# Hybrid retention and differential-attention step: attention bodies turned by one weight unit, GpSimd's list rearranged, and x times sigmoid(x) as one ScalarE operation

## The chip, the cores and the metric

The kernel runs on one core of a Trainium2 chip. Five engines work side by side, each with its own list of instructions: TensorE (PE, its weight loads are PEld), VectorE (DVE), ScalarE (ACT), GpSimd (POOL) and SyncE (SP), which here only issues transfers. They meet through semaphores: an instruction waits until a counter has reached a number. The metric is the device time of one execution in microseconds.

## The reference

Two layers of an encoder trunk for 512 new frames (the prompt) and 32 further frames (the sample) with caches. All of it is float32. Per layer:

```python
h = rmsnorm(x, p['norm1_g'])
q_r, k_r, v_r, g_r, q_d, k_d, v_d, ga, gb = split(h @ p['w_in'])
# retention: 4 heads, rope on q_r and k_r, decayed scores, recurrent state
ret = rmsnorm(o_r, p['ret_norm_g']).reshape(B, L, RET_V) * silu(g_r)
# differential attention: 8 heads, rmsnorm and partial rope on q_d, k_d, two softmaxes
a = softmax(s[0]) - lam * softmax(s[1])
dif = (rmsnorm(a @ v_d, p['diff_norm_g']) * (1.0 - lam_init)).reshape(B, L, DIFF_W)
y = sigmoid(ga) * (ret @ p['w_branch_a']) + sigmoid(gb) * (dif @ p['w_branch_b'])
x = x + y @ p['w_out']
u = rmsnorm(x, p['norm2_g']) @ p['w_up']         # then a 3-tap causal convolution c over rows
a, g = split(c)
x = x + (silu(g) * a) @ p['w_down']
```

Also returned are the new keys and values, the retention states and the last two rows of u.

## The kernel before

The 544 rows lie as columns: `x` is 8 chunks (KC) of 128 features by 544 rows. To multiply float32 with float32 precision, every factor is split in a rounded part and a remainder (`hl1[:, c, 0]` and `hl1[:, c, 1]`, `whi` and `wlo`), and each product is three matmuls: high by high, high by low, low by high. The weights are cut into units of 8 chunks by 256 columns. A unit is loaded to `raw` (two slots) by SP, rounded to `whi` by ScalarE in two halves (`hi`, L1007, two activations) and its remainder formed by GpSimd in two halves (`lo`, L490). SP loads a unit into a slot once `lo` of the unit two before is done, and PE starts a unit when its `lo` is done (semaphore `w_ready`).

A layer is a list of phases, `ORDER`. Every engine has one program that follows it, and a semaphore's due number is counted from it. Nothing is scheduled by a planner: the order of each engine is the order of its code.

- S: the mean of squares of x per row. ScalarE squares (`norm_chunk`, L1031), VectorE adds the squares (`norm_sum`, L1499), PE sums over partitions (`stats`, L616), VectorE and GpSimd form the reciprocal root `rs1`. Only eviction needs `rs1`, so matmuls may run on the unscaled `hl1`.
- D, four bodies of two attention heads: units q, k, v and the merge gate ga. `n_unit` makes five row tiles of q, k, v (four of 128 rows, one of 32, L641 to L650). ScalarE evicts each tile. VectorE normalises and rotates q and k (L1577 to L1599); PE transposes them (`feature_transposes`, L669; for q after the second tile of v). In the attention loop of ten steps PE makes scores (L730), VectorE their maxima, ScalarE exponentials, VectorE the weighted difference (`combine`, L1654), PE turns it (L746) and multiplies by v (L765, L774). Between these, 24 of the gate unit's 32 chunks of three matmuls are dealt out (`gate_chunks`, `GATE_SHARE`, L790 to L792).
- R, two bodies of two retention heads: units qk, v, gate per head. At a head's end ScalarE copies the state out, waits for `rsr` (a mean by VectorE, a root by GpSimd, a product by VectorE) and scales five tiles of the output (L1271); then it rounds the next unit's weights.
- M: merge gates, branch projections and the output projection, 16 units; the branch operands are transposed, scaled and split meanwhile (`ret_chunk`, `ret_lo`, `dif_chunk`, `scale_dif`).
- F and G: the feed-forward layer in two halves of 11 up units (`t_tile`) and 8 down units (`down`, L961). Per up unit: eviction (L1931 to L1936), three taps (L1364 on ScalarE, L1943 twice on VectorE), tanh of half the gate (L1370), (tanh + 1) times the gate (`gated`, L1950), times half the other column (`product`, L1957), rounding on ScalarE (`gated_hi`, L1375) and the remainder (`product_lo`, L1963). The down projection takes chunks 0 to 9 first and chunk 10 when its remainder is done.

At the launch ScalarE's queue loads the parameters and the 8 chunks of x, and SP the first two units. PE begins with `stats`.

Of the kernel before, what the change touches and what calls it, by code (L numbers as in the profile page):

```python
# [78 lines left out]
ORDER = [("S", 1), ("D", 4), ("R", 2), ("M", 1), ("F", 1), ("G", 1)]  # L79
# [155 lines left out]
def program(nc, A, known):  # L235
# [4 lines left out]
    with ctx:  # L240
# [64 lines left out]
        mer = sb("mer", [P, KC, TOK], F32, mix)  # L305
        with ExitStack() as s:
# [3 lines left out]
            rawq = sb("rawq", [P, TILES, UC], F32, s)  # L310
# [12 lines left out]
        with ExitStack() as s:  # L323
            tb = sb("tb", [P, KC, TOK], F32, s)
            with ExitStack() as s2:
                decay = sb("decay", [P, 2, SEQ], F32, s2)
                rk = sb("rk", [P, TILES, UC], F32, s2)
                gs = sb("gs", [P, TILES, UC], F32, s2)
                oret = sb("oret", [P, KC, TILES, P], F32, s2)
            with ExitStack() as s2:  # L330
                squares_of_dif = sb("squares_of_dif", [P, TILES, 512], F32, s2)
            hl2 = sb("hl2", [P, KC, 2, TOK], F32R, s)
        with ExitStack() as s:
# [4 lines left out]
            kz = sb("kz", [P, TILES, RET_DK], F32, s)  # L338
        mix.close()
# [13 lines left out]
        M_BANKS = ("mm0", "mm1", "t", "o")  # L353

# [6 lines left out]
        FIRST = dict(D=0, R=16, M=28, F=44, G=55)  # L361

        def units(phase, l, i):
# [4 lines left out]
            if phase == "R":  # L368
                return [wide(i * 6 + FIRST[phase] + q) for q in range(6)]
            if phase == "M":  # L370
                return [wide(FIRST[phase] + q) for q in range(16)]
# [4 lines left out]
            return []  # L376

        UNITS = dict(S=0, D=4, R=6, M=16, F=FB + KC, G=FB + KC)
        LEN = dict(D=[UNIT] * 4, R=[UNIT] * 6, M=[UNIT] * 16, F=[UNIT] * FB + [DU] * KC, G=[UNIT] * FB + [DU] * KC)
# [4 lines left out]
        def slot(phase, j):  # L384
            return (j + (phase == "G")) % 2
# [24 lines left out]
        def sync_program(S):  # L410
# [9 lines left out]

            e.dma_start(prob[:, :, 0:4 * DIFF_HD], A["lambdas"]).then_inc(*S.up("lambdas", "in", n=16))
            with S.layers() as l:
                for phase, _ in ORDER:
                    with S.body(phase) as i:
                        us = units(phase, l, i)
                        assert len(us) == UNITS[phase]
                        if phase == "D":
# [11 lines left out]
                        elif phase == "R":  # L439
                            for j, what in enumerate(us):  # L440
                                load_unit(phase, j, what)
                                if j == 1:
# [8 lines left out]
                                    e.dma_start(decay[:, :, :].rearrange("p h n -> p (h n)"),  # L451
                                                         A["tab_decay"][:, ds(i * 2 * SEQ, 2 * SEQ)]).then_inc(
                                                             *S.up("decay_in", "d", n=16))
                                if j in (1, 4):
                                    hh = j // 3

                                    e.wait_ge(*(S.at("dve_free_s1", ("snew", 0)) if hh else S.at("dve_free_s1", k=0)))
                                    e.dma_start(sin[:, :], A["state_ret"][ds(l, 1), 0, ds(i * 2 + hh, 1)]
                                             .rearrange("a h d e -> d (a h e)")).then_inc(*S.up("sin_in", ("s", hh), n=16))
# [3 lines left out]

            e.wait_ge(*S.at("w_ready", k=-2))
            for a in (0, UNIT // 2):
                e.dma_start(raw[:, 0, a:a + UNIT // 2], A["w_units"][0, 0, :, a:a + UNIT // 2]).then_inc(*S.up("raw0", n=16))
# [15 lines left out]
        def pool_program(S):  # L482
            e = S.e

            def lo(phase, j):
                n = prep_len(phase, j)
                s = slot(phase, j)
                for part, (a, b) in enumerate(((0, n // 2), (n // 2, n))):
                    e.wait_ge(*S.at("hi_ready", ("hi", j, part) if phase == "P" else None, None if phase == "P" else 2 * j - 1 + part))
                    ins = e.tensor_tensor(wlo[:, s, a:b], raw[:, s, a:b], whi[:, s, a:b].bitcast(F32), ALU.subtract)  # L490
                ins.then_inc(*S.up("w_ready", ("lo", j)))
# [18 lines left out]
            with S.layers() as l:  # L510
                with S.body("S"):
                    norm_power("s0")

# [3 lines left out]
                    e.memset(rawq[:, NT, :], 0.0).then_inc(*S.up("pool_step"))  # L517
# [16 lines left out]
                with S.body("R") as i:  # L534
                    for hh in range(2):
                        for j in range(3 * hh + 1, 3 * hh + 4):
                            lo("R", j)
                        e.wait_ge(*S.at("dve_step", ("ms", "ret", hh)))
                        e.tensor_tensor(rsr[:, :], msr[:, :], mhalf[:, 0:TILES], ALU.pow).then_inc(*S.up("pool_step", ("rstd", "ret", hh)))
# [17 lines left out]
        def pe_program(S):  # L557
# [50 lines left out]
            def stats(bank):  # L608

                acquire(bank, dve=2)  # L610
                e.wait_ge(*S.at("sq_ready", k=0))
                e.wait_ge(*S.at("acc_ready", k=0))
# [1496 lines left out]
```

## Time and profile before

| | |
|---|---|
| median of 3 executions | 2383.86 us (2383.45 to 2386.69) |
| the profiled execution | 2388.49 us |
| its span, first to last instruction | 2386.6 us |
| mean granted TensorE clock | 0.993 of full speed |
| busy: PE, PEld, DVE, ACT, POOL | 96%, 92%, 47%, 40%, 36% |
| DMA | 81 GB/s over the span |

The profile comes from one execution. The busy shares add up what an engine did; the waits tell who held it. A row of a timeline gives start, duration, engine, line of the kernel, operation, output and inputs by the program's names, their shapes, how many instructions are merged in the row, and in brackets the idle time before it and what ended it.

### The profile page before, as it was taken

How to read it: one execution, taken by the hardware profiler on the slowest of the kernel's cores; microseconds unless marked ns; L12 is line 12 of the kernel's file. 1: busy time of each engine (PE TensorE's matmuls, PEld its weight loads, DVE VectorE, ACT ScalarE, POOL GpSimd, SP SyncE). 2: the span in 40 equal slices, each digit the busy share in tenths (PEclk: the TensorE clock that was granted, in tenths of full speed). 3: DMA queues.
4: the chain of work that ended last, by engine and by line, in shares of the span. 5: the costliest groups of instructions: out<-in, count | busy, mean ns of one | idle time of the engine just before them, and what ended most of it. 6: DMA issues, size and time to landing. Idle time of an engine off the chain costs nothing.

```text
span 2386.6 us, 50229 instructions
## 1 busy us (share of the span) xinstructions
PE 2297.6 (96%) x17560; PEld 2188.9 (92%) x17560; DVE 1131.4 (47%) x1918; ACT 966.5 (40%) x1829; POOL 851.3 (36%) x380
## 2 busy tenths in 40 slices
PE   5999999999999999999999999999999999999999
PEld 5788889889999999999988898798999999999999
DVE  3644453333545576156344644533345455742663
ACT  3544553333423343244335545533343234422443
POOL 3243232223433343343451342232333443434433
PEclk9999999999999999999999999999999999999999
DMA  4132212121222222322232122122122222223223
GB/s 150 51 102 70 85 60 68 60 90 60 89 72 89 83 88 70 108 89 73 80 99 72 63 83 85 51 83 86 60 72 75 72 89 89 84 75 101 90 67 105
DMA packets 81237, 193.28 MB, mean 81 GB/s; under 512 B 7232, under 2 KB 36000, under 8 KB 81056
## 3 DMA queue, kind: packets, MB, share of 16 engines
q1 hardware_dynamic: 59120, 172.38, 22.0%
q10 hardware_dynamic: 21936, 18.56, 2.4%
q8 instruction: 104, 1.70, 0.3%
q14 instruction: 77, 0.63, 0.1%
HBM read 177.50 MB, written 13.42 MB: 80 GB/s over the span
## 4 chain that ended last, share of the span: by engine, by line
issue 57%; PE 25%; POOL 14%; DVE 2%; ACT 1%; POOLq 0%; DVEq 0%; ACTq 0%
POOL wlo L490 11%; PE ps L602 6%; PE ps L604 6%; PE ps L603 6%; POOL rstd L496 3%; PE ps L961 2%; PE ps L962 2%; PE ps L963 2%; DVE ca L1943 1%; PE ps L641 0%; PE ps L642 0%; PE ps L643 0%; PE ps L669 0%; DVE af L1957 0%; DVE odif L1828 0%
## 5 line engine op out<-in xcount | busy, mean ns | idle before, releaser
L490 POOL TENSOR_TENSOR wlo<-raw,whi 128x1024 fp32r<-128x1024 f32 (+1 forms) x330 | 758.7, 2320 | 1338.4 <-ACT whi L1007 1338.4
L602 PE MATMUL ps<-hl,whi 128*128 128x272 f32 x2496 | 723.6, 290 | 2.4 <-DVE hl L1847 2.4
L604 PE MATMUL ps<-hl,wlo 128*128 128x272 f32 x2496 | 719.6, 288 | 0.0
L603 PE MATMUL ps<-hl,whi 128*128 128x272 f32 x2496 | 718.2, 288 | 0.0
L602 PEld LDWEIGHTS ps<-hl,whi 128*128 128x128 f32 x2496 | 471.6, 189 | 4.3 <-issue 2.8
L604 PEld LDWEIGHTS ps<-hl,wlo 128*128 128x128 f32 x2496 | 470.1, 188 | 0.0
L603 PEld LDWEIGHTS ps<-hl,whi 128*128 128x128 f32 x2496 | 469.7, 188 | 0.0
L641 PE MATMUL ps<-whi,hl 128*128 128x256 f32 x1536 | 446.6, 291 | 11.7 <-ACT rk L1234 10.2
L642 PE MATMUL ps<-wlo,hl 128*128 128x256 f32 x1536 | 438.9, 286 | 0.0
L643 PE MATMUL ps<-whi,hl 128*128 128x256 f32 x1536 | 438.1, 285 | 0.0
L1007 ACT ACTIVATE whi<-raw 128x1024 fp32r<-128x1024 f32 (+1 forms) x330 | 313.2, 996 | 224.0 <-PE ps L963 177.2
L641 PEld LDWEIGHTS ps<-whi,hl 128*128 128x128 f32 x1536 | 296.4, 193 | 18.9 <-ACT rk L1234 11.5
L642 PEld LDWEIGHTS ps<-wlo,hl 128*128 128x128 f32 x1536 | 295.7, 193 | 1.1
L643 PEld LDWEIGHTS ps<-whi,hl 128*128 128x128 f32 x1536 | 296.5, 193 | 0.0
L961 PE MATMUL ps<-act,whi 128*128 128x272 f32 (+1 forms) x704 | 206.1, 293 | 8.1 <-DVE act L1963 7.9
L962 PE MATMUL ps<-act,whi 128*128 128x272 f32 (+1 forms) x704 | 205.8, 292 | 0.0
L963 PE MATMUL ps<-act,wlo 128*128 128x272 f32 (+1 forms) x704 | 204.8, 291 | 0.0
L1943 DVE SCALAR_TENSOR_TENSOR ca<-up,par,ca 128x546 f32<-128x546 f32 x176 | 167.0, 949 | 79.5 <-ACT ca L1364 59.5
L961 PEld LDWEIGHTS ps<-act,whi 128*128 128x128 f32 x704 | 134.6, 191 | 9.9 <-DVE act L1963 8.8
L963 PEld LDWEIGHTS ps<-act,wlo 128*128 128x128 f32 x704 | 134.4, 191 | 0.0
L962 PEld LDWEIGHTS ps<-act,whi 128*128 128x128 f32 x704 | 134.4, 191 | 0.0
L1364 ACT ACTIVATE ca<-up,par 128x546 f32<-128x546 f32 x88 | 74.5, 846 | 66.0 <-DVE up L1936 46.1
(214 smaller groups left out, 2926.5 us busy)
## 6 DMA issues: line engine op xcount, KB each, us to landing
raw<-in_w_units_dram SPq DMA_DIRECT2D x266, 512.0 KB, 4.7
raw<-in_w_down_units_dram SPq DMA_DIRECT2D x64, 352.0 KB, 3.3
out_new_k_prompt_dram<-rawk ACTq DMA_DIRECT2D x8, 512.0 KB, 3.0
out_new_v_prompt_dram<-vd ACTq DMA_DIRECT2D x8, 512.0 KB, 3.0
x<-in_x_dram ACTq DMA_DIRECT2D x8, 272.0 KB, 11.4
out_y_dram<-x SPq DMA_DIRECT2D x8, 272.0 KB, 5.7
kc_n<-in_cache_k_dram SPq DMA_DIRECT2D x8, 256.0 KB, 2.9
vc_n<-in_cache_v_dram SPq DMA_DIRECT2D x8, 256.0 KB, 3.3
```

The lines of the kernel that those rows point to most:

```text
L490: ins = e.tensor_tensor(wlo[:, s, a:b], raw[:, s, a:b], whi[:, s, a:b].bitcast(F32), ALU.subtract)
L602: e.matmul(out, wh, hi, start=(c == 0), stop=False)
L603: e.matmul(out, wh, lo, start=False, stop=False)
L604: ins = e.matmul(out, wl, hi, start=False, stop=(c == KC - 1))
L641: e.matmul(out, hi, wh, start=(c == 0), stop=False)
L642: e.matmul(out, hi, wl, start=False, stop=False)
L643: ins = e.matmul(out, lo, wh, start=False, stop=(c == KC - 1))
L961: e.matmul(out, wh, hi, start=(k == 0), stop=False)
L962: e.matmul(out, wh, lo, start=False, stop=False)
L963: ins = e.matmul(out, wl, hi, start=False, stop=(k == FB - 1))
L1007: e.activation(whi[:, s, a:b], raw[:, s, a:b], ACT.Copy).then_inc(*S.up("hi_ready", ("hi", j, part)))
L1943: e.scalar_tensor_tensor(out=ca[:, s, :], in0=up[:, j % 2, s, v:v + GP], scalar=w(2 + v, j, s), in1=ca[:, s, :], op0=ALU.mult, op1=ALU.add ...
```

## The change

- A unit of query weights moves: the first body's q unit is made in phase S, chunk by chunk into five PSUM banks (`S_BANKS`), and `stats` stands between its seventh and eighth chunk; each D body then makes k, v, ga and the q unit of the next body (the last one the query-key unit of retention head 0). R loses its first unit and becomes one body of four heads.
- In the attention loop `fill` deals out all 32 chunks of ga, then 32 chunks of row tiles of the next q and 8 of its sample tile: 16 ahead of the key transposes, 2 ahead of each of the first two scores, 4 or 5 per step, and 6 ahead of the last `values`.
- GpSimd's list in D follows the units: `power` for q stands behind the first `lo`, `power` for k behind the second, and the `lo` for the next body's k is the last. In S its `lo` stands ahead of the root of the mean.
- At the launch x is loaded by both queues, the first unit in two halves by SP between chunks of x, and the 27 columns of gains ahead of the other parameters. For the first norm of a layer the squares are formed and summed in S; all eight go through `acc`, so that `stats` has 6 matmuls in place of 12.
- In R the scaling of a head's output is dealt out over the first unit of the next head. In M `scale_dif` is dealt out one tile at a time and `ret_ready` waits chunk by chunk.
- In F and G ScalarE's `Silu` replaces tanh and VectorE's `gated` is gone; `product` is one product. At the end of the up units `hi` of the second down unit stands behind `gated_hi`.

ScalarE holds one set of function tables at a time: the program before loads one once, the changed one at the launch, in each S and in each F.

```diff
-ORDER = [("S", 1), ("D", 4), ("R", 2), ("M", 1), ("F", 1), ("G", 1)]
+ORDER = [("S", 1), ("D", 4), ("R", 1), ("M", 1), ("F", 1), ("G", 1)]
...
+            for c in range(0, KC, 2):
+                e.dma_start(x[:, c, :], A["x"][c]).then_inc(*S.up(f"x_in{c}", "x", n=16))
+                if c < 4:
+                    a = c * UNIT // 4
+                    e.dma_start(raw[:, 0, a:a + UNIT // 2], A["w_first"][0, :, a:a + UNIT // 2]).then_inc(*S.up(f"first{c // 2}", "in", n=16))
...
                 with S.body("S"):
-                    norm_power("s0")
...
+                    lo("S", 1)
+                    norm_power("t")
                 with S.body("D") as p:
                     lo("D", 1)
+                    power(20, "q")
                     lo("D", 2)
-                    power(20, "q")
+                    power(20, "k")
                     lo("D", 3)
-                    power(20, "k")
                     lo("D", 4)
...
                 with S.body("S"):
                     start()
-                    stats("s0")
+                    e.wait_ge(*S.at("w_half", k=0))
+                    for m in range(TILES):
+                        acquire(S_BANKS[m], act=1, dve=int(m == NT))
+                    for c in range(KC):
+                        if c == KC // 2:
+                            e.wait_ge(*S.at("w_ready", k=0))
+                        for m in range(NT):
+                            if m in (0, 2):
+                                half_ready(c, m // 2)
...
+                            e.matmul(out, hi, wh, start=(c == 0), stop=False)
+                            e.matmul(out, hi, wl, start=False, stop=False)
+                            ins = e.matmul(out, lo, wh, start=False, stop=(c == KC - 1))
...
+                        if c == KC - 2:
+                            stats("t")
...
-                    t_tile(3, 0, 0, hl1, act=1)
+                    fill(FILL_FIRST)
...
+                    fill(FILL_MID)
                     scores(0)
+                    fill(FILL_MID)
                     scores(1)
                     for n in range(10):
                         if n + 2 < 10:
                             scores(n + 2)
-                        gate_chunks(GATE_SHARE[n])
+                        fill(FILL_SHARE[n])
                         weighted(n)
                         if n:
                             values(n - 1)
                         if n == 5:
                             cached_keys(1)
+                    fill(len(FILL) - filled[0])
                     values(9)
...
-        GATE_SHARE = (3, 2, 2, 2, 1, 2, 2, 2, 4, 4)
+        FILL_FIRST = 16
+        FILL_MID = 2
+        FILL_SHARE = (5, 5, 5, 4, 4, 5, 5, 5, 4, 4)
...
+                with S.body("S"):
+                    hi("S", 1, 0)
+                    hi("S", 1, 1)
+                    for c, part in CUT:
+                        e.wait_ge(*S.at("h_lo", k=0 if part else c - KC))
+                        norm_square(c, part)
...
+                                if tt == 3:
+                                    hi("D", 4, 0)
+                                    hi("D", 4, 1)
...
+                                if u == 0 and m:
+                                    scale_ret(hh - 1, m - 1)
+                                    if m == NT:
+                                        scale_ret(hh - 1, NT)
...
-                        e.activation(th[:, :], ca[:, 1, :], ACT.Tanh, scale=0.5).then_inc(*S.up("act_step", key=("th", j)))
+                        e.activation(th[:, :], ca[:, 1, :], ACT.Silu).then_inc(*S.up("act_step", key=("th", j)))
...
                     first_tap(FB - 1, 0)
+                    last_rows(FB - 1)
+                    gated_hi(FB - 1)
                     hi(phase, FB + 1, 0)
                     hi(phase, FB + 1, 1)
-                    last_rows(FB - 1)
-                    gated_hi(FB - 1)
...
-                            if j == 3 and t == 0:
-                                scale_dif(0)
+                            if j == 2:
+                                scale_dif(0, t, t + 1)
+                            elif t == 0:
+                                scale_dif(0, NT, TILES)
+                            else:
+                                scale_dif(1, t - 1, t)
...
-                        e.scalar_tensor_tensor(out=af[:, :], in0=th[:, :], scalar=0.5, in1=ca[:, 0, :],
-                                               op0=ALU.mult, op1=ALU.mult).then_inc(*S.up("dve_step", key=("af", j)))
+                        e.tensor_tensor(af[:, :], th[:, :], ca[:, 0, :], ALU.mult).then_inc(*S.up("dve_step", key=("af", j)))
```

How the lists stand at three places. On PE, the end of an attention body before: the transposes of the last weights (L752), the values of the step before (L765), then at once the last values (L774).

```order
L752 MATMUL ps<-small,prob 128x64 x4
L752 MATMUL ps<-small,prob 32x64
L567 ISA
L765 MATMUL ps<-vd,aT 128x128 x4
L567 ISA
L768 ISA
L774 MATMUL ps<-vc_n,aTs 32x128 x4
L774 MATMUL ps<-vd,aTs 32x128
```

And now (L818, L831 and L840 are the same three):

```order
L818 MATMUL ps<-small,prob 128x64 x4
L818 MATMUL ps<-small,prob 32x64
L571 ISA
L831 MATMUL ps<-vd,aT 128x128 x4
L767 MATMUL ps<-whi,xs 64x256
L768 MATMUL ps<-wlo,xs 64x256
...
L571 ISA
L834 ISA
L840 MATMUL ps<-vc_n,aTs 32x128 x4
L840 MATMUL ps<-vd,aTs 32x128
```

Six chunks of the sample tile of the next q (L767, L768) stand between them now. On ScalarE, the turn from one retention head to the next before: the state is copied (L1260), the output scaled (L1271), and only then the next unit rounded (L1007) and its tiles evicted (L1234).

```order
L1260 ACTIVATE sq<-ps 128x256
...
L1265 DMA out_state_ret_sample_dram<-sq 128x256
L1267 ISA
L1271 ISA
L1271 ACTIVATE oret<-oret,rsr 128x2x128
...
L1271 ACTIVATE oret<-oret,rsr 32x2x128
L1005 ISA
L1007 ACTIVATE whi<-raw 128x1024 x2
L1227 ISA
L1234 ACTIVATE rk<-ps,rs 128x256
```

And now:

```order
L1376 ACTIVATE sq<-ps 128x256
...
L1381 DMA out_state_ret_sample_dram<-sq 128x256
L1327 REGISTER_ALU
L1076 ACTIVATE whi<-raw 128x1024 x2
L1339 REGISTER_ALU
L1346 ACTIVATE rawq<-ps,rs 128x256
...
L1313 REGISTER_ALU
L1314 ACTIVATE oret<-oret,rsr 128x2x128
```

The rounding (L1076) and two evictions (L1346) stand ahead of the first scaling (L1314). On ScalarE again, the end of the up units in F before: the last first tap (L1364), the rounding of the second down unit (L1007), the last rows (L1382), the rounding of the last product (L1375).

```order
L1364 ACTIVATE ca<-up,par 128x546
L1002 REGISTER_ALU
L1007 ACTIVATE whi<-raw 128x704 x2
L1381 REGISTER_ALU
L1382 ACTIVATE cs<-up 128x2x2
...
L1375 ACTIVATE act<-af 128x546
```

And now (G's list ends in the same way):

```order
L1476 ACTIVATE ca<-up,par 128x546
L1493 REGISTER_ALU
L1494 ACTIVATE cs<-up 128x2x2
...
L1487 ACTIVATE act<-af 128x546
L1068 REGISTER_ALU
L1072 REGISTER_ALU
L1076 ACTIVATE whi<-raw 128x704 x2
```

The product's rounding (L1487) now stands ahead of the weights' (L1076).

## Rows read from the trace of the kernel before

**Rows 1.** The page's busy times by engine: us, share, instructions.

```profile
PE 2297.6 (96%) x17560; PEld 2188.9 (92%) x17560; DVE 1131.4 (47%) x1918; ACT 966.5 (40%) x1829; POOL 851.3 (36%) x380
```

**Rows 2.** The waits of PE: line, awaited, total us, times, longest.

```profile
PE ps L616 <- DVE acc L1499: 28.8, 1, 28.8
PE ps L669 <- DVE rawq L1599: 17.3, 8, 2.2
PE ps L641 <- ACT rk L1234: 10.2, 6, 2.2
PE ps L961 <- DVE act L1963: 7.9, 4, 2.0
PE ps L774 <- ACT odif L1165: 7.6, 8, 1.0
PE ps L730 <- ACT prob L1131: 6.3, 8, 0.8
PE ps L602 <- DVE hl L1847: 2.4, 2, 1.2
PE ps L616 <- ACT sq L1031: 2.1, 3, 1.7
...
PE ps L669 <- DVE hl L1847: 1.4, 2, 0.7
```

**Rows 3.** Windows: length, busy by engine (instructions), then granted clock.

```profile
28.80:33.10 4.30, 4.30 (x24) 4.26 (x24) 3.37 (x16) 0.83 (x2) 0.00 (x0) 1.00 0.00 0
33.10:49.00 15.90, 15.90 (x114) 15.89 (x113) 1.81 (x4) 3.79 (x6) 9.32 (x9) 1.00 0.48 159
49.00:62.30 13.30, 13.30 (x114) 13.30 (x113) 4.70 (x5) 5.65 (x8) 8.30 (x3) 1.00 0.25 88
155.00:158.40 3.40, 3.40 (x18) 3.40 (x18) 1.62 (x4) 0.00 (x0) 3.30 (x1) 0.50 0.53 206
1144.90:1148.30 3.40, 3.40 (x18) 3.40 (x17) 0.41 (x2) 2.46 (x4) 2.73 (x2) 0.50 0.00 0
1204.90:1226.00 21.10, 17.95 (x141) 17.48 (x140) 2.67 (x6) 5.15 (x9) 9.30 (x9) 0.92 0.29 85
```

**Rows 4.** Groups of ScalarE by line: busy us, mean ns, idle before.

```profile
L1007 ACT ACTIVATE whi<-raw 128x1024 fp32r<-128x1024 f32 (+1 forms) x330 | 313.2, 996 | 224.0 <-PE ps L963 177.2 <-PE ps L604 21.4 <-DVE hr L1553 14.1
L1030 ACT ACTIVATE hl<-x,par 128x544 fp32r<-128x544 f32 (+1 forms) x45 | 31.2, 693 | 76.6 <-DVE x L1916 62.6 <-DVE x L2003 6.4 <-issue 3.9
L1031 ACT ACTIVATE sq<-x 128x544 f32<-128x544 f32 (+1 forms) x40 | 23.4, 586 | 0.0
L1030 ACT ACT_TABLE_LOAD x1 | 1.3, 1283 | 11.2 <-DMA x<-in_x_dram 11.2
```

**Rows 5.** Timeline at the launch (VectorE) and at the second layer's start (ScalarE).

```profile
18.80 2.79 DVE L1499 TENSOR_TENSOR acc<-acc,sq 128x544 f32<-128x544 f32 x1
...
1207.06 0.63 ACT L1038 ACTIVATE xs<-hl 128x512 fp32r<-128x512 f32 x1 [0.34 <-DVE hl L1492]
```

**Rows 6.** Timeline of the first D body, GpSimd and VectorE.

```profile
64.28 4.87 POOL L490 TENSOR_TENSOR wlo<-raw,whi 128x1024 fp32r<-128x1024 f32 x2 [4.84 <-ACT whi L1007]
...
64.51 2.41 DVE L1593 TENSOR_TENSOR rawq<-rawq,small 128x160 f32<-128x160 f32 x1
...
79.46 0.33 DVE L1593 TENSOR_TENSOR rawk<-rawk,small 128x160 f32<-128x160 f32 x1
```

**Rows 7.** Timeline of ScalarE at the turn of a retention head.

```profile
424.95 2.11 ACT L1271 ACTIVATE oret<-oret,rsr  x5 [2.37 <-DVE rsr L1809]
```

**Rows 8.** Timeline at the end of F's up units, VectorE and GpSimd.

```profile
929.72 0.79 DVE L1943 SCALAR_TENSOR_TENSOR ca<-up,par,ca 128x546 f32<-128x546 f32 x1
...
934.53 2.93 DVE L1943 SCALAR_TENSOR_TENSOR ca<-up,par,ca 128x546 f32<-128x546 f32 x2 [1.41 <-ACT ca L1364]
937.50 2.12 DVE L1957 SCALAR_TENSOR_TENSOR af<-th,ca 128x546 f32<-128x546 f32 x1
...
935.06 3.97 POOL L490 TENSOR_TENSOR wlo<-raw,whi 128x704 fp32r<-128x704 f32 x2 [9.17 <-ACT whi L1007]
```

More of the change, by code:

```diff
@@ L986, in program, with filled_at @@
         SOFF = [0, 512, 896, 1152]
-        GATE_SHARE = (3, 2, 2, 2, 1, 2, 2, 2, 4, 4)
-        GATE_AT = [next(n for n in range(10) if sum(GATE_SHARE[:n + 1]) >= KC * t) for t in (1, 2, 3)]
+        FILL = ([("g", t, c) for t in range(4) for c in range(KC)] + [("q", t, c) for t in range(NT) for c in range(KC)]
+                + [("s", 0, c) for c in range(KC)])
+        FILL_FIRST = 16
+        FILL_MID = 2
+        FILL_SHARE = (5, 5, 5, 4, 4, 5, 5, 5, 4, 4)
+        FILL_DONE = {}
+        for end in range(KC, len(FILL) + 1, KC):
+            kind, t, _ = FILL[end - 1]
+            FILL_DONE[(kind, t)] = ([-1] if end <= FILL_FIRST else []) + [
+                n for n in range(10) if FILL_FIRST + 2 * FILL_MID + sum(FILL_SHARE[:n + 1]) >= end] + [10]
+        def filled_at(n):
+            return [tile for tile, at in FILL_DONE.items() if at[0] == n]
         def act_program(S):
@@ L1549, in dve_program, with sample_sum @@
             with S.layers() as l:
+                def sample_sum(buf, bank, key, *name):
+                    e.wait_ge(*S.at(f"act_free_{bank}", ("rest",) + key))
+                    e.wait_ge(*S.own())
+                    e.scalar_tensor_tensor(out=buf, in0=pv(bank, DEC, UC), scalar=rs1[0:DEC, NT:TILES], in1=rest[:, 0:UC],
+                                           op0=ALU.mult, op1=ALU.add).then_inc(*S.up(f"dve_free_{bank}", ("rest",) + name))
                 with S.body("S"):
-                    norm_mean("s0")
+                    for c, part in CUT:
+                        if c and part != 0:
+                            norm_sum(c, part)
+                    norm_mean("t")
                     e.wait_ge(*S.at("rs_ready", "rstd"))
                     e.tensor_scalar(hr[:, :], rs1[:, :], 0.5, None, ALU.mult).then_inc(*S.up("dve_step"))
+                    e.wait_ge(*S.at("pool_step", "zeroed"))
+                    sample_sum(rawq[0:DEC, NT, :], S_BANKS[NT], ("N", 0, NT), "q")
                 with S.body("D") as p:
@@ L1556, in dve_program @@
                     e.wait_ge(*S.at("pool_step", k=0))
-                    def sample_sum(buf, bank, key, name):
-                        e.wait_ge(*S.at(f"act_free_{bank}", ("rest",) + key))
-                        e.wait_ge(*S.own())
-                        e.scalar_tensor_tensor(out=buf, in0=pv(bank, DEC, UC), scalar=rs1[0:DEC, NT:TILES], in1=rest[:, 0:UC],
-                                               op0=ALU.mult, op1=ALU.add).then_inc(
-                            *S.up(f"dve_free_{bank}", ("rest", name)))
                     def qk_sums(name):
@@ L1945, in taps, with product @@
                                 *S.up("dve_step", key=("taps", j, s) if v == 2 else None))
-                    def gated(j):
+                    def product(j):
                         e.wait_ge(*S.at("act_step", ("th", j)))
-                        e.wait_ge(*S.own())
-                        e.scalar_tensor_tensor(out=th[:, :], in0=th[:, :], scalar=1.0, in1=ca[:, 1, :],
-                                               op0=ALU.add, op1=ALU.mult).then_inc(*S.up("dve_step"))
-                    def product(j):
                         if j:
```

475 lines of the change are left out of this document (270 added, 205 removed).

## The prediction

> **What bounds the kernel now.** I read the busy line of the page first, then PE's waits, then windows and timelines of the places where PE waits. PE is busy for 2297.6 us, 96% [rows 1], so no other engine sets the pace over any long stretch, and the change takes no large matmul work out of PE. What can be won is PE's idle time and what PE loses when its clock falls. The waits [rows 2] name some 84 us, and the reader should sort them by what the change reaches: 28.8 at the launch, 17.3 at the query transposes, 10.2 at the turns of retention heads, 7.9 ahead of the last down chunk, 7.6 + 6.3 at the start and the end of the attention bodies, 2.4 + 1.4 in the merge and 2.1 at the squares. Two windows show the second loss: behind a wait 18 matmuls took 3.40 us at a granted clock of 0.50, where the same number at the pace of a whole unit (114 in 13.30) takes 2.10 [rows 3]. Such a stretch costs 1.3 us. It comes behind some of the 2 us waits, not all.
>
> **The launch.** Before, x stands behind the parameters: ScalarE's table load had been idle until 11.2 for it [rows 4], `stats` waits until 28.8, runs to 33.1, and the first unit ends at 49.0 [rows 2, 3]. Now PE can do seven chunks of that unit while squares are formed. What ends last is `stats`. ScalarE has ahead of the last sum: 9 splits of 0.69, 2 roundings of 1.0, `xs` 0.63, a second table load of 1.28, two roundings of the next unit, 2.0, and the squares, 8 x 0.59 [rows 4, 5]: 6.2 + 2.0 + 0.6 + 1.3 + 2.0 + 4.7 = 16.8 us. It starts when the first chunk of x lands, 11.2 before and earlier now; I take 8, hence 25 if x never holds it and about 29 with some waiting for x. VectorE then adds the last sums, and GpSimd's two halves of `lo` can each hold one of them: the row blocked so took 2.79, and a free operation on a tile of about that size 0.79 [rows 5, 8], so up to 4.0 more. `stats` starts at 33 or so. Behind it stand 6 matmuls (4.30 / 24 each, 1.1), the eighth chunk (13.30 / 8, 1.7) and the sample tile (some 1.5): 4.3 at full clock, 8.6 at half, and PE has just waited. The unit ends near 42: -7. Bounds: x as late as before, -2; x early and full clock, -14.
>
> **The second layer's start.** Before, from 1204.9 to 1226.0, 21.1 us, PE busy for 17.95 [rows 3]. Now PE does seven chunks in some 12 us and waits again. ScalarE is free at 1207.7, after `xs` [rows 5]; a table load, two roundings and 8 squares make 1.3 + 2.0 + 4.7: 1215.7. Sums blocked twice add 4.0, the last sum 0.8: 1220.5. Then 4.3 to 8.6, 1224.8 to 1229.1: I take 1227, +1 (-4 to +3, the upper end where ScalarE's squares wait as well).
>
> The Trainium skill (ScalarE: Activation LUTs, "What ACT_TABLE_LOAD costs") gives a switch of table set 1.28 us and nearly 1.4 us more for a drain. The row shows 1283 ns for the load itself, so the trace agrees with the first part; no run here yet shows a second load, in front of which work is still in the pipe. By the page both starts would be 1.4 later, an estimate that makes the sum 2.8 smaller.
>
> **The attention bodies.** Of eight bodies each waits up to 0.8 at the first scores and up to 1.0 at the last values, 6.3 and 7.6 in all [rows 2]. Two chunks ahead of each of the first scores are 6 matmuls, 0.7 at the unit's pace; the six sample chunks ahead of the last values are 12, 1.4. Both waits are covered, and the work that covers them was there anyway: -13.9 (-8 where the first is covered in part). The query transposes' 17.3 I leave. What ends there is the rotation of q. GpSimd's `lo` of 4.87 begins at 64.28 and holds two operations with both inputs in SBUF, 2.41 each, against 0.33 where GpSimd is idle [rows 6]. In the new lists q is squared after k's first tile, its power stands behind the `lo` of v and ahead of that of ga, and its rotation stands behind the eviction of k's sample: the places relative to one another are those of before. The last `lo` of a body moves into the attention loop, where `combine` has two SBUF inputs. Each blocked one would be 2.1 late; as PE now has 4 or 5 chunks per step (1.6 to 1.9) in place of mostly 2, and weights are used two steps after their scores, I cost this at nothing, and at one 2.1 per body without that cover.
>
> The Trainium skill (SBUF — State Buffer, "Who interferes with whom") calls the pair of ports that VectorE and GpSimd share an exclusive lock. The 2.41 against 0.33 agrees. By the page every two-input operation that meets a `lo` is held, hence each of the `combine`s there too; that is the slower case below.
>
> **Retention.** At a turn ScalarE waits 2.37 for `rsr` and then scales for 2.11, and only then rounds the next weights [rows 7]. PE's 10.2 in 6 waits [rows 2] ends with the evictions behind that. With rounding first and scaling dealt out over a whole unit (13.30), nothing of it is late: -10.2 (-12 to -8).
>
> **Merge.** `ret_ready` per chunk and `scale_dif` per tile take the 2.4 and the 1.4: -3.8 (0 to -4).
>
> **The ends of the up units.** PE waits four times, 7.9 [rows 2]. The chain to the last remainder gets shorter: `gated` is gone, the two taps, 2.93 for two where a free one takes 0.79, and the product, 2.12, no longer meet GpSimd's 3.97 [rows 8], because rounding the second down unit now comes after. That saves 1.3 + 1.3 and `gated`, over 2.6, more than the 2.0 waited for. But the same rounding is then late by about what the chain took between, 2.8, and GpSimd's `lo` behind it: 935.06 + 2.8 + 3.97 = 941.8. PE, which no longer waits 2.0, comes to the second down unit a little before that. I take a new wait of 1.0 each: -3.9 (-7.9 to 0).
>
> **The rest.** In F `stats` has 6 matmuls less (-1.1 per layer) but waits for one more sum: with 2.1 of waits there now [rows 2], -0.2 in all (-2 to +2.5). The table load in F stands beside the up units' matmuls and costs nothing, 1.3 each if that cover is gone. Of the half-clock stretches behind waits that go I count two, 1.3 each: -2.6 (0 to -8).
>
> Sum: -7 + 1 - 13.9 - 10.2 - 3.8 - 3.9 - 0.2 - 2.6 = -40.6. Made against the profiled execution this is 2388.5 - 40.6 = 2347.9; that execution was 4.6 above the median of 2383.86, so from the median 2343.3. All the favourable bounds together give -62, all the others -10.
>
> **The rivals.** A: the query wait goes too, because the bodies start with k and q has been finished a unit earlier. For it: q's tiles are there before the body begins. Against it: the order above, in which nothing of q's chain is issued earlier. Worth 17.3 and perhaps four stretches of 1.3: -22.5 more, 2321.
> B: only the bodies' and the turns' waits go. The launch gives 2, the second start costs 3, merge and up ends give nothing, and each body gets a new wait of 1 us in the loop: -40.6 + 5 + 2 + 3.8 + 3.9 + 8 = -17.9, 2366. For it: each of these has a new chain that ends close to the old one.
> C, slower: the loop is held. ScalarE's rounding for the next k (2.0) stands between exponentials, and GpSimd's `lo` blocks two `combine`s by 2.1 each: 6.2 per body, 49.6 over eight, 2393. For it: the same blocking at the rotation. Against it: the slack of two steps. It decides from 40.6 / 8 = 5.1 per body.
> D: the waits only change their name, since the chains behind them (rotation, sums, rounding) are as long as before: 2384.
>
> **How the numbers follow.** Forecast 2343, chance 0.62, its own range 2331 to 2356. A 0.10, B 0.17, D 0.06, C 0.05. Above lies C with half of D, below the lower half of A: 2320 to 2368 leaves out less than 0.2. A measurement of this kernel can tell 0.2%, 4.8 us, from no change: faster 0.89, same 0.05, slower 0.06.
>
> **What would show it.** Right: the waits at the first scores and last values and at the turns are gone, that at the query transposes is still about 17, the last down chunks wait for GpSimd's remainder of the second unit and not for the product, PE starts some 15 us earlier at the launch and then waits once for `acc`, and again at 1215 in the second layer. Wrong: a wait of PE in the attention loop for `combine` or an exponential; a first unit that ends at 47 or later; a query wait well under 10 us.

## The result and the profile after

The changed kernel takes 2364.68 us (median of 4 executions, 2364.39 to 2365.0) against 2383.87 before: ratio 0.9917, 95% interval 0.99 to 0.9934. It is 19.2 us faster, less than half of what was forecast. The page of its profiled execution (2364.83 us, span 2363.0) and its waits of PE, columns as in [rows 1, 2]:

```profile
PE 2298.2 (97%) x17512; PEld 2190.6 (93%) x17512; DVE 1104.9 (47%) x1868; ACT 966.2 (41%) x1825; POOL 846.8 (36%) x380
```

```profile
PE ps L674 <- DVE rawq L1713: 22.3, 8, 2.8
PE ps L698 <- DVE hl L1602: 18.0, 2, 15.8
PE ps L621 <- DVE acc L1609: 15.7, 4, 11.0
PE ps L1017 <- POOL wlo L491: 2.8, 4, 0.7
PE ps L796 <- ACT prob L1236: 2.0, 8, 0.2
PE ps L818 <- DVE ps L1743: 0.2, 1, 0.2
```

Set beside [rows 2]: the waits at the turns of retention heads (10.2), in the merge (2.4 + 1.4) and at the last values (7.6) are gone. At the first scores 2.0 of 6.3 are left. At the last down chunk 2.8 of 7.9 are left, and now for GpSimd. The launch's 28.8 has split in two, 15.8 for the first splits of x and 11.0 for `acc`; the second layer's start has waits of its own in the same two rows. And the wait at the query transposes has grown from 17.3 to 22.3.

The mean granted clock fell from 0.993 to 0.985. Windows of the changed kernel: behind the query wait of the first, the second and the last body, the end of the first unit at the launch, and from the end of the first layer's last down unit to the end of the unit that phase S makes:

```profile
70.70:74.10 3.40, 3.40 (x18) 3.40 (x17) 1.55 (x5) 0.00 (x0) 3.20 (x1) 0.50 0.24 95
152.80:159.40 6.60, 6.60 (x30) 6.02 (x30) 4.41 (x8) 0.00 (x0) 3.53 (x1) 0.50 0.32 111
...
1490.70:1494.00 3.30, 3.30 (x15) 2.90 (x15) 2.38 (x6) 0.00 (x0) 2.59 (x1) 0.50 0.55 197
```

```profile
41.00:46.90 5.90, 5.90 (x28) 5.90 (x29) 0.39 (x3) 1.65 (x4) 1.17 (x1) 0.51 0.40 110
...
1191.50:1215.30 23.80, 18.08 (x126) 17.71 (x126) 8.71 (x13) 11.04 (x18) 9.93 (x9) 0.86 0.17 56
```

All eight bodies run at 0.50 behind the query wait, where four did before. In the second, fourth, sixth and seventh body this lasts for about 7 us (the second row), twice the usual 3.4; before, only the fifth had such a double stretch. Counted in stretches of 3.4 us these are twelve against five, and over the whole span 21 against 10 (in windows of 1 us), of which five are new at the launch. The first unit ends at 46.9 in place of 49.0 [rows 3], 2.1 earlier. The second layer's start takes 23.8 in place of 21.1 [rows 3], 2.7 longer.

The attention bodies as a whole gained nothing. The query transposes of the first and the fourth body, now and then before:

```profile
68.84 1.58 PE L674 MATMUL ps<-small,rawq 128*128 128x128 f32 x10 [2.78 <-DVE rawq L1713]
...
320.31 2.64 PE L674 MATMUL ps<-small,rawq 128*128 128x128 f32 x10 [2.79 <-DVE rawq L1713]
```

```profile
70.38 1.59 PE L669 MATMUL ps<-small,rawq 128*128 128x128 f32 x10 [2.19 <-DVE rawq L1599]
...
320.28 1.59 PE L669 MATMUL ps<-small,rawq 128*128 128x128 f32 x10 [2.15 <-DVE rawq L1599]
```

Between them lie three bodies of the same work: 251.5 us now, 249.9 before.

### What makes the query wait longer

Second body of the changed kernel, first PE's start of the k unit and the query transposes, then ScalarE, GpSimd and VectorE:

```profile
130.19 0.39 PE L646 MATMUL ps<-whi,hl 128*128 128x256 f32 x1
...
152.21 2.07 PE L674 MATMUL ps<-small,rawq 128*128 128x128 f32 x9 [2.78 <-DVE rawq L1713]
```

```profile
130.51 0.27 ACT L1270 ACTIVATE odif<-ps 32x128 f32 x1 [1.01 <-PE ps L840]
132.74 2.01 ACT L1076 ACTIVATE whi<-raw 128x1024 fp32r<-128x1024 f32 x2 [1.96 <-issue]
```

```profile
133.88 4.76 POOL L491 TENSOR_TENSOR wlo<-raw,whi 128x1024 fp32r<-128x1024 f32 x2 [26.91 <-ACT whi L1076]
138.75 3.53 POOL L499 TENSOR_TENSOR rstd<-ms,mhalf 128x20 f32<-128x20 f32 x1
145.49 4.81 POOL L491 TENSOR_TENSOR wlo<-raw,whi 128x1024 fp32r<-128x1024 f32 x2 [3.21 <-ACT whi L1076]
```

```profile
142.45 1.50 DVE L1691 TENSOR_TENSOR rawq<-rawq,rstd 128x1280 f32<-128x1280 f32 x1 [3.78 <-POOL rstd L499]
...
146.15 1.94 DVE L1703 TENSOR_TENSOR rt<-rawq,small 128x160 f32<-128x160 f32 x1
148.11 2.37 DVE L1705 TENSOR_TENSOR rt<-rawq,small 128x160 f32<-128x160 f32 x1
150.52 0.33 DVE L1707 TENSOR_TENSOR rawq<-rawq,small 128x160 f32<-128x160 f32 x1
```

The same places of the second body before, PE, ScalarE, GpSimd and VectorE:

```profile
131.95 0.28 PE L641 MATMUL ps<-whi,hl 128*128 128x256 f32 x1
```

```profile
132.79 2.01 ACT L1007 ACTIVATE whi<-raw 128x1024 fp32r<-128x1024 f32 x2
```

```profile
147.18 4.87 POOL L490 TENSOR_TENSOR wlo<-raw,whi 128x1024 fp32r<-128x1024 f32 x2 [4.84 <-ACT whi L1007]
```

```profile
146.69 0.33 DVE L1589 TENSOR_TENSOR rt<-rawq,small 128x160 f32<-128x160 f32 x1
...
147.41 2.41 DVE L1593 TENSOR_TENSOR rawq<-rawq,small 128x160 f32<-128x160 f32 x1
149.85 2.38 DVE L1595 TENSOR_TENSOR rawq<-rawq,small 128x160 f32<-128x160 f32 x1
```

The row to read is ScalarE's rounding of v: 0.84 us behind the start of the k unit before (132.79 - 131.95), 2.55 now (132.74 - 130.19). The loop of the bodies now turns at this place (the first body, which has no turn ahead of it, enters the loop here, and its rounding is 2.40 behind). ScalarE first evicts the last values, which PE has only just made, and then stands idle for 1.96 with nothing awaited that the profile shows. Remainder of v, power for q and both scalings stand behind that. So the rotation starts 15.96 behind the k unit in place of 14.74, while GpSimd's next `lo` has kept its place (15.30, before 15.23). Before, two of the six operations were done when `lo` held the next two, 2.41 and 2.38; now the rotation meets it from its first operation, and the first two take 1.94 and 2.37 where a free one takes 0.33. The same number is held; what is lost is the start ahead of it. It is so in all eight bodies: the means over them are 2.41 and 2.38 for the third and fourth operation before, 1.96 and 2.38 for the first and second now, and about 0.33 for the others.

### The profile page after: what moved, and what is told of

Its sections match the earlier page's. It is cut to its first block, busy times and chain, and to the rows that moved or that the text cites. A ratio compares the mean times of both kernels' runs of the same rounds, so it can differ in the third digit from the quotient of the medians.

```text
span 2363.0 us, 49688 instructions
## 1 busy us (share of the span) xinstructions
PE 2298.2 (97%) x17512; PEld 2190.6 (93%) x17512; DVE 1104.9 (47%) x1868; ACT 966.2 (41%) x1825; POOL 846.8 (36%) x380
## 4 chain that ended last, share of the span: by engine, by line
issue 74%; POOL 20%; PE 5%; DVE 1%; POOLq 0%; DMA 0%; ACT 0%; ACTq 0%; DVEq 0%
POOL wlo L491 16%; POOL rstd L499 3%; PE ps L1017 2%; PE ps L1018 2%; PE ps L1019 2%; POOL rsr L543 0%; DVE hl L1602 0%; DMA x<-in_x_dram 0%; POOLq L490 0%; POOLq L226 0%; POOL rs L505 0%; POOL qz L524 0%; POOL odif L520 0%; POOLq L165 0%; POOLq L498 0%
## 5 line engine op out<-in xcount | busy, mean ns | idle before, releaser
L606 PE MATMUL ps<-hl,whi 128*128 128x272 f32 x2432 | 705.0, 290 | 0.0
L608 PE MATMUL ps<-hl,wlo 128*128 128x272 f32 x2432 | 701.9, 289 | 0.0
L607 PE MATMUL ps<-hl,whi 128*128 128x272 f32 x2432 | 700.5, 288 | 0.0
L606 PEld LDWEIGHTS ps<-hl,whi 128*128 128x128 f32 x2432 | 460.3, 189 | 1.5
L608 PEld LDWEIGHTS ps<-hl,wlo 128*128 128x128 f32 x2432 | 458.8, 189 | 0.0
L607 PEld LDWEIGHTS ps<-hl,whi 128*128 128x128 f32 x2432 | 458.3, 188 | 0.0
L1076 ACT ACTIVATE whi<-raw 128x1024 fp32r<-128x1024 f32 (+1 forms) x330 | 313.1, 996 | 230.7 <-PE ps L1019 183.5
L646 PE MATMUL ps<-whi,hl 128*128 128x256 f32 x1216 | 355.7, 293 | 0.0
L647 PE MATMUL ps<-wlo,hl 128*128 128x256 f32 x1216 | 348.4, 287 | 0.0
L648 PE MATMUL ps<-whi,hl 128*128 128x256 f32 x1216 | 347.7, 286 | 0.0
L646 PEld LDWEIGHTS ps<-whi,hl 128*128 128x128 f32 x1216 | 236.1, 194 | 6.3 <-DVE rawq L1663 2.1
L647 PEld LDWEIGHTS ps<-wlo,hl 128*128 128x128 f32 x1216 | 235.3, 194 | 1.1
L648 PEld LDWEIGHTS ps<-whi,hl 128*128 128x128 f32 x1216 | 235.7, 194 | 0.0
```

The source lines that it names most:

```text
L606: e.matmul(out, wh, hi, start=(c == 0), stop=False)
L607: e.matmul(out, wh, lo, start=False, stop=False)
L608: ins = e.matmul(out, wl, hi, start=False, stop=(c == KC - 1))
L646: e.matmul(out, hi, wh, start=(c == 0), stop=False)
L647: e.matmul(out, hi, wl, start=False, stop=False)
L648: ins = e.matmul(out, lo, wh, start=False, stop=(c == KC - 1))
```

## The experiments

All are timed beside the kernel before, whose medians were 2385.5, 2386.0 and 2384.2 in the three sittings. Where it is not said otherwise, the edit is one of the changed kernel, 2364.7. That kernel was not timed again beside them, so a difference from it is uncertain by the 2 us that the kernel before moved between sittings.

**GpSimd's remainder of the gate unit waits for the rotation of q.**

```diff
                     power(20, "q")
+                    e.wait_ge(*S.at("dve_step", ("rope", "q")))
                     lo("D", 2)
```

> The changed kernel with one wait added: GpSimd begins the remainder of the merge-gate unit only when the rotation of q is done. Theory 1 in its sharper form (GpSimd blocks the rotation, 1.96 + 2.37 for two operations of 0.33): the rotation ends 3.7 us earlier, 1 us ahead of PE, the waits and the half-clock stretches go: 2332. Rival 1 (the chain is late by its start, ScalarE's rounding of v 1.7 us later than before, and blocking matters little): about half of the wait stays, 2350. Rival 2 (the held remainder of the gate unit becomes late): a new wait for GpSimd behind v, 2350 to 2365.

Measured: 2344.99 (ratio to before 0.9825, 0.9812 to 0.9838), 19.7 less than the changed kernel. The query wait is gone; a wait of 13.8 for k's rotation has come at the key transposes. VectorE in the second body, rotation of q and of k:

```profile
142.32 0.33 DVE L1704 TENSOR_TENSOR rt<-rawq,small 128x160 f32<-128x160 f32 x1
142.68 0.33 DVE L1706 TENSOR_TENSOR rt<-rawq,small 128x160 f32<-128x160 f32 x1
...
156.56 2.50 DVE L1706 TENSOR_TENSOR rt<-rawk,small 128x160 f32<-128x160 f32 x1
159.10 2.40 DVE L1708 TENSOR_TENSOR rawk<-rawk,small 128x160 f32<-128x160 f32 x1
```

```profile
PE ps L675 <- DVE rawk L1714: 13.8, 8, 1.8
```

The blocking is the cause of the query wait; its time fell short of the expected 2332 since k's rotation is blocked in the same way by the next `lo`, a link that neither theory had named.

**The query transposes stand behind the fourth tile of v.**

```diff
-                        if m == 1:
+                        if m == 3:
                             e.wait_ge(*S.at("tables", k=0))
...
-                            if u == 1 and m == 2:
+                            if u == 1 and m == NT:
```

> The changed kernel with the query transposes behind the fourth row tile of v in place of the second, nothing else moved on GpSimd. Theory 1 (the rotation of q simply ends too late for its place, and each of the eight waits of 2.8 us also drops the clock): PE reaches the transposes 5.7 us later, so the whole 22.3 us of waiting and eight half-clock stretches of 1.3 us go: 2364.7 - 22 - 11 = 2332. Rival (the next link, the rotation of k or the first scores, is just as late): half or more comes back as a wait at the key transposes or the scores, 2348 or more.

Measured: 2362.62 (2352.35 to 2365.86 over 4 executions; 0.9908, 0.9893 to 0.9922). The rival is right: PE no longer waits for q, and waits as long for k (the profile is that of the fastest execution).

```profile
PE ps L674 <- DVE rawk L1713: 22.7, 8, 2.9
```

To ask for a result later moves a wait on; to end the blocking takes it away.

**Both remainders wait for the rotations.**

```diff
+                    e.wait_ge(*S.at("dve_step", ("rope", "q")))
                     lo("D", 2)
                     power(20, "k")
+                    e.wait_ge(*S.at("dve_step", ("rope", "k")))
                     lo("D", 3)
```

> The changed kernel with two waits added on GpSimd: the remainder of the gate unit begins when the rotation of q is done, that of the next unit when the rotation of k is done. Theory (both rotations are late only because GpSimd blocks two of their operations by about 2 us each): the 13.8 us at the key transposes that were left with one wait go, and the half-clock stretches behind them: 2345 - 14 - 6 = 2325. Rival (the key chain is late by itself): 8 us or more stays at the key transposes, 2337 to 2345.

Measured: 2323.76 (0.9737, 0.9723 to 0.975), 40.9 less than the changed kernel. All waits at both transposes are gone, and no stretch of half clock stands behind them in any body. All of PE's waits:

```profile
PE ps L700 <- DVE hl L1604: 17.5, 2, 15.3
PE ps L623 <- DVE acc L1611: 16.6, 4, 10.3
PE ps L1019 <- POOL wlo L491: 2.9, 4, 0.7
PE ps L798 <- ACT prob L1238: 1.9, 8, 0.2
PE ps L820 <- DVE ps L1745: 0.2, 1, 0.2
```

22.3 us of waits made 40.9 us of time. The rest is clock: its mean rose from 0.985 to 0.993, and PE's busy time for the same matmuls fell from 2298.2 to 2279.6, by 18.6. ScalarE's rounding of v is as late as in the changed kernel, 2.57 behind the k unit in the second body; without the blocking that costs PE nothing.

**The kernel before, with the first of these waits alone.**

```diff
+                    e.wait_ge(*S.at("dve_step", ("rope", "q")))
                     lo("D", 3)
                     power(20, "k")
```

> The kernel before with one wait added: GpSimd begins the remainder of the gate unit only when the rotation of q is done. Theory (the query wait never depended on which unit a body begins with, only on GpSimd): the 17.3 us and four half-clock stretches go, or come back in part at the key transposes as in the changed kernel with the same edit: 2384 - 10 to -23 = 2361 to 2374. Rival (in the old order the remainder of the gate unit becomes late): 2380 or more.

Measured: 2361.33 (0.9897, 0.9882 to 0.9912), 24.7 less than before. The whole query wait goes, and none comes at the key transposes. (2.3 of the gain lie elsewhere in its profile: the first sum at the launch was waited for 26.5 in place of 28.8.) One line in the old order is worth as much as the whole change (the medians lie 3.4 us apart, their ratios' intervals overlap).

**Squares first, and power first.** The two edits concern the starts of the chains.

```diff
+                    for c, part in CUT:
+                        e.wait_ge(*S.at("h_lo", k=0 if part else c - KC))
+                        norm_square(c, part)
                     hi("S", 1, 0)
                     hi("S", 1, 1)
-                    for c, part in CUT:
-                        e.wait_ge(*S.at("h_lo", k=0 if part else c - KC))
-                        norm_square(c, part)
```

> The changed kernel with ScalarE's squares of phase S ahead of the rounding of the second unit, so that GpSimd's remainder starts behind the sums. Theory (at both starts the sums end last, because ScalarE rounds first and GpSimd then blocks two sums by 2.4 each): stats begins 5 to 6 us earlier at the launch and about 4 earlier in the second layer, 2364.7 - 9.5 = 2355. Rival (the second unit's remainder becomes the last to end): PE waits for GpSimd ahead of the second unit, 2360 to 2365.

Measured: 2354.84 (0.987, 0.9855 to 0.9884), 9.8 less, as expected. Why, is seen in the launch of the changed kernel, VectorE, ScalarE and GpSimd:

```profile
28.26 10.32 DVE L1609 TENSOR_TENSOR acc<-acc,sq 128x544 f32<-128x544 f32 x7 [2.83 <-ACT sq L1104]
...
29.02 5.63 DVE L1609 TENSOR_TENSOR acc<-acc,sq 128x544 f32<-128x544 f32 x1
```

```profile
22.05 0.63 ACT L1116 ACTIVATE xs<-hl 128x512 fp32r<-128x512 f32 x1 [4.77 <-DVE hl L1602]
...
23.73 1.28 ACT L1076 ACT_TABLE_LOAD   x1
25.02 2.01 ACT L1076 ACTIVATE whi<-raw 128x1024 fp32r<-128x1024 f32 x2
...
34.68 3.05 ACT L1104 ACTIVATE sq<-x 128x544 f32<-128x544 f32 x5 [5.01 <-DVE acc L1609]
```

```profile
29.44 4.63 POOL L491 TENSOR_TENSOR wlo<-raw,whi 128x1024 fp32r<-128x1024 f32 x2
```

The seven sums take 10.32 (first row), and one of them 5.63 of that (second row): it began just ahead of GpSimd's `lo` and was held through both of its halves, to 34.65, where a free sum takes 0.73. ScalarE meanwhile stands still for 5.01 because its two buffers of squares are full. With squares first the seven sums are one run:

```profile
25.77 5.43 DVE L1609 TENSOR_TENSOR acc<-acc,sq 128x544 f32<-128x544 f32 x7 [0.94 <-ACT sq L1104]
```

The edit on the chain of q:

```diff
-                    lo("D", 1)
                     power(20, "q")
+                    lo("D", 1)
...
+                    square(rawq, "q")
                     for u, (name, buf) in enumerate((("k", rawk), ("v", vd))):
...
-                            if u == 0 and m == 0:
-                                square(rawq, "q")
```

> The changed kernel with the squares of q ahead of ScalarE's first rounding of a body, and GpSimd's power for q ahead of its remainder of v. Theory (the query wait grew from 17.3 to 22.3 because the chain of q stands behind the rounding of v, which now comes behind the turn of ScalarE's loop): the rotation starts before GpSimd's next remainder does, and the wait falls to 17 or less, with a new wait of 0 to 1 us for the remainder of v per body: 2355 to 2366. Rival (the start of the chain doesn't matter, since the rotation stands behind k's sample tile anyway): the wait stays at 22 and v's remainder is late on top, 2366 to 2373.

Measured: 2362.11 (2355.17 to 2366.97; 0.9899, 0.9884 to 0.9914). The query wait falls to 14.6, but 11.5 come for the remainder of v, 1.4 per body in place of the 0 to 1 expected (the profile is that of the slowest of five executions). The start of the chain matters, and the conflict moves: both scalings now meet the remainder of v.

```profile
140.17 3.53 DVE L1690 TENSOR_TENSOR rawq<-rawq,rstd 128x1280 f32<-128x1280 f32 x1 [3.79 <-POOL rstd L499]
143.87 3.41 DVE L1693 TENSOR_TENSOR rawq<-rawq,par 128x1280 f32<-128x1280 f32 x1 [0.17 <-DVE rawq L1690]
```

**Parts undone.** These four edits put a part of the change back as it was. No chunks ahead of the scores and the last values:

```diff
-        FILL_MID = 2
-        FILL_SHARE = (5, 5, 5, 4, 4, 5, 5, 5, 4, 4)
+        FILL_MID = 0
+        FILL_SHARE = (7, 6, 6, 5, 5, 6, 6, 5, 5, 5)
```

> The changed kernel without the chunks ahead of the first scores and ahead of the last values (the ten chunks are dealt into the steps of the loop, sum unchanged). Theory (these chunks and nothing else cover the two waits): the waits of the kernel before come back, 6.3 - 2.0 and 7.6 us, 2364.7 + 12 = 2377. Rival (the longer steps of the loop alone give the slack): within 2 us of 2364.7.

Measured: 2369.19 (2364.25 to 2374.17 over 6 executions; 0.9929, 0.9916 to 0.9942). The waits came back as expected; the time did not:

```profile
PE ps L840 <- ACT odif L1270: 7.6, 8, 0.9
PE ps L796 <- ACT prob L1236: 6.0, 8, 0.7
```

7.6 + 6.0 - 2.0 = 11.6 of waits, 4.5 of time, which lies within the 10 us by which the executions differ among themselves. The mean granted clock of this profile is 0.989 against 0.985, so PE lost less to its clock: in the bodies stand eight half-clock stretches in place of twelve. Why is not settled.

Scaling at the retention turn (the block `scale_ret(hh - 1, m - 1)` behind each tile of the next head's first unit is taken out):

```diff
+                                if m == 0 and hh and u == 0:
+                                    for i in range(TILES):
+                                        scale_ret(hh - 1, i)
                                 if m == 0:
                                     hi("R", j + 1, 0)
```

> The changed kernel with the scaling of a retention head's output put back at the turn, ahead of the rounding of the next unit. Theory (this part was worth its 10.2 us of waits and one half-clock stretch): 2364.7 + 10 to 12 = 2375 to 2377, a wait at the next head's first matmuls in six places. Rival (the new order of units hides it anyway): within 3 us of 2364.7.

Measured: 2373.53 (0.9946, 0.9933 to 0.996), 8.8 more (6.9 if both are taken by their ratio to the kernel before); a wait of 5.5 in six places came back, not 10.2. How the rest divides is not settled.

Rounding of the second down unit put back ahead of the product's:

```diff
+                    hi(phase, FB + 1, 0)
+                    hi(phase, FB + 1, 1)
                     last_rows(FB - 1)
                     gated_hi(FB - 1)
-                    hi(phase, FB + 1, 0)
-                    hi(phase, FB + 1, 1)
```

> The changed kernel with the rounding of the second down unit put back ahead of the last rows and the rounding of the last product. Theory (the order of the two roundings won the 5.1 us): waits for the product come back at the last down chunk, near the old 2.0 less the 0.7 of the operation that is gone, with some half-clock stretches: 2364.7 - 2.8 + 5 + 1.5 to 3 = 2368 to 2370. Rival (the shorter chain suffices): the wait for GpSimd goes and nothing replaces it, 2361 to 2363.

Measured: 2367.49 (0.9929, 0.9916 to 0.9943), 2.8 more. PE waits 4.7 for the product in place of 2.8 for GpSimd.

Tanh and two products in feed-forward (of the edit, the half in `product` and the text of `gated` are left out here):

```diff
-                        e.activation(th[:, :], ca[:, 1, :], ACT.Silu).then_inc(*S.up("act_step", key=("th", j)))
+                        e.activation(th[:, :], ca[:, 1, :], ACT.Tanh, scale=0.5).then_inc(*S.up("act_step", key=("th", j)))
...
                         evict(j, 0, 0)
+                        gated(j)
                         evict(j, 0, 1)
```

> The changed kernel with tanh of half the gate, (tanh + 1) times the gate and half of the product put back in feed-forward, so that only one table set is used. Theory (x times sigmoid in one operation is a small term: the chain at the end of the up units was shortened mostly by the order of the roundings): the two table loads in phase S go, up to -1.3 each at stats, the wait at the last down chunk grows by less than 1 us in four places: 2362 to 2367. Rival (the operation was worth most of the 5.1 us won at the ends of the up units): 2370 or more.

Measured: 2364.72 (0.9913, 0.99 to 0.9927), the changed kernel's own time. The waits at the last down chunk rise from 2.8 to 5.9; those for `acc` fall from 15.7 to 12.3 without table loads in phase S. The second figure is weak: in the seven other edits that leave the starts as they are this row reads 13.5 to 16.7. So the one operation and its table loads cancel in the time, and what a load costs at a start isn't resolved. The Trainium skill (ScalarE: Activation LUTs, "What ACT_TABLE_LOAD costs") gives about 2.66 for a switch, 1.28 of it the load; the row of the load agrees, 1.28, and what it says of the rest no run here shows.

**Both remainders held, and squares first.** The two edits above together.

> Both waits of GpSimd and the squares of phase S ahead of the rounding. Theory (the two losses lie in different stages and add): 2325 - 9.8 = 2315. Rival (the body then starts too early for its first rounding, and part comes back): 2320 to 2325.

Measured: 2310.93 (2308.08 to 2312.17; 0.9684, 0.9671 to 0.9697), 75 us less than before and four times the gain of the change; 2315 was expected. The mean granted clock of its profiled execution, the fastest of five, is 0.999.

## Why the prediction was wrong

**Holds.** PE is the bound, and waits and clock were all that could be won. By the waits, retention (-10.2), the merge (-3.8), the last values and first scores (13.9 to 2.0) came as worked out. The ends of the up units gave 5.1 where 3.9 was forecast, with the new wait on GpSimd as named, 0.7 each in place of 1.0. In F ScalarE was idle for 2.0 ahead of each table load, and no wait of PE stands behind it.

**The step that failed** is "The query transposes' 17.3 I leave". It compared where q's instructions stand relative to one another, and these were indeed unchanged. It did not ask when the first of them starts. The loop's turn on ScalarE now lies ahead of the rounding of v, 1.7 us; that was enough to push the rotation fully under GpSimd's `lo`. The term is +5.0 of waits and seven more half-clock stretches, some 9 us by the 1.3 each of the prediction, in place of 0. This outweighs the waits that the bodies lost: -11.9 + 5.0 + 9 is about +2, where -13.9 was forecast. That GpSimd is the cause of the wait is shown by holding it back: -19.7 with one wait, -40.9 with two. With two the rounding of v is as late as ever and PE does not wait. That the late start made the difference from 17.3 to 22.3 is read from the rows of the second body and shown by runs in part: with power first the wait fell to 14.6, but that edit moved other things too.

**Mis-sized terms.** The launch was forecast at -7 and gave -2.1, the layer start +1 and +2.7. I let ScalarE finish its squares between 25 and 29; they were done at 37.7. Two waits were missing in that sum. `xs` waited 4.77 for VectorE's remainders of x, up to 2.70 each beside GpSimd's first `lo` where a free one takes 0.78, so that ScalarE came to its table load at 23.7. And the one sum that GpSimd holds, 5.63, holds the squares back too, by 5.01, through two buffers; I had about its length on VectorE, as 2 x 2 us in two sums, and left out the way back to ScalarE. In the second layer ScalarE stood idle for 2.70 ahead of its table load with nothing awaited that the profile shows, which stands in no term, and for 2.18 for the sums. The first scores kept 2.0. The outer bounds were also added wrongly: the favourable ones make -66 and the others -12.5, not -62 and -10.

**Where the time went.** The two profiled executions by stretches of the same work (the start of the query transposes and the ends of units are the marks):

| stretch | before | now | difference |
|---|---|---|---|
| launch, to the end of the first unit | 49.0 | 46.9 | -2.1 |
| to the fourth body's query transposes | 271.3 | 273.4 | +2.1 |
| to the end of the first layer | 884.6 | 871.2 | -13.4 |
| the second layer's start | 21.1 | 23.8 | +2.7 |
| to its fourth body's query transposes | 272.5 | 274.6 | +2.0 |
| to the end | 888.1 | 873.1 | -14.9 |

The gain lies behind the bodies. Of the -28.3 there, waits make 22.1 (10.2, 3.8, 5.1 and 1.5 at each end of a fourth body); the other 6 are not divided here.

**The reference point.** The two spans differ by 23.6 and the medians by only 19.2, because the profiled execution before lay 4.6 above its median and the one after at its median. The prediction carried a sum from that execution over to the median undiminished.

**The rivals.** B, which expected the launch to give 2 and the second start to cost 3, named 2366 and was right in these two terms. It was wrong in that merge and up ends give nothing, and looked for the loss in the attention loop, where PE waits for nothing but the 2.0 at the scores; that its sum came out 1.3 from the measurement is luck. C's blocking in the loop did not occur: no `combine` was held, as its 64 operations took 0.35 to 0.75 by their size in both kernels. In the first body GpSimd's `lo` ran from 102.25 to 106.96, and the `combine`s next to it ended at 102.02 and began at 110.00. So the slack of two steps, by which the prediction set C aside, was not put to the test. A, that the query wait goes with the new order, was refuted: it needs a held `lo`.

## What to carry to other kernels

When two engines block one another, the order of their lists does not say how many operations meet; ask when each starts, and make the one with slack wait for the one without. When a loop's turn is moved to another place of the work, the engine that finishes last at the turn starts the next body late, and all that stands behind its first instruction shifts. Where the clock falls behind waits, count it with the wait: here 22.3 us of waits were worth 40.9.

## What the runs showed of the hardware

- Behind query waits of 2.15 to 2.19 us the clock fell to 0.50 in four of eight bodies, behind 2.78 to 2.80 in all eight. It stayed there for 3.4 us or for about 7. Behind the key waits of 1.7 us on average that were left with one held `lo` it fell in five of eight.
- GpSimd's subtraction holds not only small operations: a VectorE product over 128x1280 took 3.53 in place of 1.50 beside it, and a sum over 128x544 took 5.63 in place of 0.73, through two subtractions of 2.33 each.
- A sum of waits alone can miss the time by half or more: 22.3 us of waits that went were worth 40.9, and 11.6 that came back (no chunks ahead of scores and last values) 4.5, the clock falling more often in one case and less often in the other.
- ScalarE stood idle for 1.96 at the turn of the bodies' loop with nothing awaited. Before, the turn lay at another place of the work; ScalarE's idle time there was 0.93, and no wait of PE stands behind it.
